# Gathers of the output stage released by the stores of the blocks in use, and the last two gate units split on VectorE

**Trace summary.** The page is one execution under the profiler, slowest core; times in us unless marked ns, Lnnn a source line. Parts: engine busy times, 40 slices in busy tenths (PEclk is TensorE's granted clock), DMA queues, the critical chain, the costliest instruction groups (busy, mean ns, idle before and its releaser), DMA issues. The chain is left out here.

```text
span 1788.1 us, 26258 instructions
## 1 busy us (share of the span) xinstructions
PE 1679.0 (94%) x10034; PEld 1384.6 (77%) x10035; DVE 906.0 (51%) x991; ACT 592.5 (33%) x1017; POOL 410.8 (23%) x285
## 2 busy tenths in 40 slices
PE   7999999999999989999989999997899999996997
PEld 7878888877877767777878887885777777784786
DVE  5202777202134137742899226224768889941674
ACT  5211222231111136642344335113544443443332
POOL 1011111111211101003200121000356565652330
PEclk9999999999999999999789999998999999998999
DMA  6211222323456312017865434234767778733452
GB/s 224 78 54 60 80 79 80 107 84 115 133 182 191 103 66 66 28 52 241 255 198 140 165 124 139 82 95 172 253 219 271 274 285 305 283 129 141 142 188 94
DMA packets 117130, 267.17 MB, mean 149 GB/s; under 512 B 13027, under 2 KB 60851, under 8 KB 117036
## 3 DMA queue, kind: packets, MB, share of 16 engines
q1 hardware_dynamic: 101068, 211.08, 36.0%
q0 software_dynamic: 8320, 30.43, 5.2%
q10 hardware_dynamic: 7648, 24.35, 3.8%
HBM read 194.27 MB, written 71.55 MB: 149 GB/s over the span
## 5 line engine op out<-in xcount | busy, mean ns | idle before, releaser
L2224 DVE TENSOR_TENSOR ex_wlo<-ex_raw,ex_whi 128x1024 fp32r<-128x1024 f32 x102 | 162.2, 1591 | 10.6 <-ACT ex_whi L2218 7.3
L2802 PE MATMUL rt_p<-ex_whi,ex_xh 128*128 x280 | 113.6, 406 | 15.6 <-DVE ex_wlo L2224 8.9
L2220 DVE CAST ex_whi<-ex_raw 128x1024 fp32r<-128x1024 f32 x96 | 107.8, 1123 | 40.3 <-DMA ex_raw<-experts 36.6
L271 PE MATMUL rest_p<-hi_h,whi_in 128*128 128x512 f32 (+1 forms) x480 | 121.2, 361 | 0.0
L271 PE MATMUL rest_p<-lo_h,whi_in 128*128 128x512 f32 (+1 forms) x480 | 119.6, 357 | 0.0
L271 PE MATMUL rest_p<-hi_h,wlo_in 128*128 128x512 f32 (+1 forms) x480 | 119.6, 357 | 0.0
L2804 PE MATMUL rt_p<-ex_whi,ex_xl 128*128 x280 | 109.9, 392 | 0.0
L2803 PE MATMUL rt_p<-ex_wlo,ex_xh 128*128 x280 | 109.7, 392 | 0.0
L271 PEld LDWEIGHTS rest_p<-hi_h,whi_in 128*128 128x128 f32 x480 | 79.7, 188 | 21.6 <-issue 7.6
L945 POOL TENSOR_TENSOR wlo_in<-wraw_in,whi_in 128x1024 fp32r<-128x1024 f32 x18 | 43.9, 2439 | 227.4 <-ACT whi_in L908 227.3
L914 ACT ACTIVATE rest_out<-rest_p 128x1024 f32<-128x1024 f32 x20 | 20.5, 1026 | 214.2 <-PE rest_p L271 210.6
(11 more groups left out here) (415 smaller groups left out, 3992.2 us busy)
## 6 DMA issues: line engine op xcount, KB each, us to landing
ex_raw<-experts SPq DMA_DIRECT2D x96, 512.0 KB, 6.2
wraw_in<-units SPq DMA_DIRECT2D x36, 512.0 KB, 4.2
y_slots<-ex_y ACTq DMA_DIRECT2D x35, 512.0 KB, 4.1
rest<-rest_out SPq DMA_DIRECT2D x20, 640.0 KB, 5.6
scan_e<-erow SPq DMA_DIRECT2D x32, 256.0 KB, 4.8
xtok<-conv_tok SPq DMA_DIRECT2D x10, 640.0 KB, 3.4
z_x<-x SPq DMA_DIRECT2D x10, 512.0 KB, 4.0
ao_gate<-rest SPq DMA_DIRECT2D x8, 640.0 KB, 5.9
```

Source lines behind the costliest of these rows:

```text
L271: mm = pe.matmul(out[:, n, 0:size], w[:, kk, :], h[:, kk, c:c + size], start=(kk == 0 and w is whi and h is hi), stop=(kk == ktiles - 1 an ...
L2220: eng.tensor_copy(self.hi[:, e % 2, n, :], self.raw[e % 2][:, n, :]).then_inc(self.w_hi[n], 1)
L2224: eng.tensor_tensor(self.lo[:, e % 2, n, :], self.raw[e % 2][:, n, :], self.hi[:, e % 2, n, :].bitcast(F32), ALU.subtract).then_inc(self.w ...
L2802: pe.matmul(gu[s][:, :], xh[s][:, kk, :], hi, start=(kk == 0), stop=False)
```

**Old kernel.**

- time, median of 3 (range): 1792.2 us (1790.76 to 1797.99)
- time of the profiled execution: 1789.94 us
- its span: 1788.1 us
- granted TensorE clock, mean of the span: 0.974
- PE busy (share): 1679.0 us (94%)
- DVE busy (share): 906.0 us (51%)
- ACT busy (share): 592.5 us (33%)
- POOL busy (share): 410.8 us (23%)

**Task.**

```python
x = x + mixed @ P['w_out'][i]
x = x + hier_moe(rmsnorm(x, P['g_ffn'][i]), ...)      # two of 16 experts for each token
x = x + jax.nn.sigmoid(rmsnorm(x, P['g_ple'][i]) @ P['w_ple_gate'][i]) * (p[i] @ P['w_ple_proj'][i])
return rmsnorm(x, P['g_final'])
```

**Patch.** SyncE fills the last block of `y_slots` early from `x1` (a defined value for it), and ScalarE's own store of that block waits for this. VectorE computes from the routing how often each of the two store semaphores has been raised when the blocks in use are stored. GpSimd loads these two counts into registers and waits on them ahead of the gathers of tiles 0 to 3; the waits for all 35 stores move to just ahead of the gather of tile 4. Units 6 and 7 are split wholly on VectorE (ScalarE made the high part before), and the second half of `combine(1)` moves behind the norm of tile 0.

```diff
+            sp.dma_start(d["y_slots"][(NBLK - 1) * P:NBLK * P, :], k.x1[:, 0, :]).then_inc(ew.last_filled, 16)
             for t in range(NT):
                 sp.wait_ge(pp_copied, t + 1)
...
             dve.tensor_copy(r.token[:, :], pp[0][:, 160:160 + NBLK]).then_inc(token_set, 1)
+
+            dve.tensor_copy(r.n_used[:, :], upto[:, N_EXP - 1:N_EXP]).then_inc(ew.used_step, 1)
+            dve.wait_ge(ew.used_step, 1)
+            dve.tensor_scalar(r.half[:, :], r.n_used[:, :], 1, None, ALU.logical_shift_right).then_inc(ew.used_step, 1)
+            dve.wait_ge(ew.used_step, 2)
+            dve.tensor_scalar(r.stores[:, 1:2], r.half[:, :], 16.0, 16.0, ALU.mult, ALU.add)
+            dve.tensor_tensor(r.half[:, :], r.n_used[:, :], r.half[:, :], ALU.subtract).then_inc(ew.used_step, 1)
+            dve.wait_ge(ew.used_step, 3)
+            dve.tensor_scalar(r.stores[:, 0:1], r.half[:, :], 16.0, 16.0, ALU.mult, ALU.add).then_inc(ew.used_step, 1)
             for n in range(6):
                 ew.split_lo(dve, 0, n)
...
             y_copy(NBLK - 1, 0)
+            act.wait_ge(ew.last_filled, 16)
             store(NBLK - 1, 0)
...
-    def split_hi(self, act, n):
-        act.wait_ge(self.w_in[n - 6], 16)
-        act.activation(self.hi[n][:, :], self.raw[n][:, :], ACT.Copy).then_inc(self.w_hi, 1)
-
-    def split_lo(self, eng, n):
-        eng.wait_ge(self.w_hi, n - 5)
-        eng.tensor_tensor(self.lo[n][:, :], self.raw[n][:, :], self.hi[n][:, :].bitcast(F32), ALU.subtract).then_inc(self.w_lo, 1)
+    def split(self, dve, n):
+        dve.wait_ge(self.w_in[n - 6], 16)
+        dve.tensor_copy(self.hi[n][:, :], self.raw[n][:, :]).then_inc(self.w_hi, 1)
+        dve.wait_ge(self.w_hi, n - 5)
+        dve.tensor_tensor(self.lo[n][:, :], self.raw[n][:, :], self.hi[n][:, :].bitcast(F32), ALU.subtract).then_inc(self.w_lo, 1)
...
                 sp.wait_ge(y_in[n][0], 16)
+            sp.wait_ge(y_stored[0], 8 * (NBLK + 1) + 16)
             final.load(sp)
...
-            pool.wait_ge(y_stored[0], 8 * (NBLK + 1) + 16)
-            pool.wait_ge(y_stored[1], 8 * (NBLK - 1) + 16)
+            pool.wait_ge(ew.used_step, 4)
+            pool.wait_ge(ew.last_filled, 16)
+            counts = [pool.value_load(r.stores[0:1, s:s + 1], min_val=16, max_val=8 * (NBLK + 1) + 16) for s in range(2)]
+            for s in range(2):
+                pool.wait_ge(y_stored[s], counts[s])
+                pool.sem_inc(used_stored, 1)
+            pool.wait_ge(used_stored, 2)
+
+            pool.wait_ge(ew.w_used[3], NBLK + 2)
             gather(0)
             gather(1)
             norm.root(pool, 0)
             gather(2)
             norm.root(pool, 1)
             for t in range(NT + 1):
+                if t == 1:
+
+                    pool.wait_ge(y_stored[0], 8 * (NBLK + 1) + 16)
+                    pool.wait_ge(y_stored[1], 8 * (NBLK - 1) + 16)
                 if t + 3 < NT:
                     gather(t + 3)
...
-            for n in (6, 7):
-                w.split_hi(act, n)
             square(0)
...
-            w.split_lo(dve, 6)
-            w.split_lo(dve, 7)
+            w.split(dve, 6)
+            w.split(dve, 7)
             combine(0)
+            combine(1, (0,))
             norm.scale(dve, 0)
-            combine(1)
             norm.apply(dve, 0, x[:, 0, :], xn[0][:, :])
+            combine(1, (1,))
             norm.scale(dve, 1)
```

More of the change, by code:

```diff
@@ L2160, in __init__ @@
         self.token = k.at("slot_token", [P, NBLK], I32, O_KEEP + 384)
+        self.n_used = k.at("blocks_used", [P, 1], I32, O_KEEP + 768)
+        self.half = k.at("blocks_half", [P, 1], I32, O_KEEP + 800)
+        self.stores = k.at("stores_used", [P, 2], I32, O_KEEP + 832)
 class ExpertWeights:
@@ L2178, in __init__ @@
         self.w_used = k.sems(None, *(f"ex_w_used{n}" for n in range(6)))
+        self.used_step, self.last_filled = k.sems(None, "blocks_used_step", "last_block_filled")
         self.x = [k.at(f"ex_x{s}", [P, D], F32, o) for s, o in enumerate((O_X, O_X + 4096, O_W + 27 * 4096, O_W + 28 * 4096))]
@@ L2942, in stage_output @@
         p_in = k.sems(ctx, "pg_p_in0", "pg_p_in1", "pg_p_in_last")
-        combined, part, turned, hi_s, lo_s = k.sems(ctx, *(f"cm_{n}" for n in ("combined", "part", "turned", "hi", "lo")))
+        combined, part, turned, hi_s, lo_s, used_stored = k.sems(ctx, *(f"cm_{n}" for n in (
+            "combined", "part", "turned", "hi", "lo", "used_stored")))
         tile_done, sig, gated, added, stored = k.sems(ctx, "pg_tile", "pg_sig", "pg_gated", "pg_added", "pg_stored")
@@ L3067, in _, with combine @@
         def _(dve):
-            def combine(t):
-                for n, view in enumerate((first, second)):
+            def combine(t, ways=(0, 1)):
+                for n in ways:
+                    view = (first, second)[n]
                     dve.wait_ge(y_in[n][t % 2], 16 * (t // 2 + 1))
@@ L3158, in build @@
         m_hi, m_lo = split_pair(k, "m")
-        x1 = k.at("x1", [P, NT, D], F32, O_R2)
+        x1 = k.x1 = k.at("x1", [P, NT, D], F32, O_R2)
         r = Routing(k)
```

**Outcome.** Change in run time: -0.29%.

| | before | after |
|---|---|---|
| time, median (range) of 20 runs each | 1793.72 us (1790.76 to 1798.42) | 1788.31 us (1780.99 to 1796.05) |
| ratio after to before, 95% interval | | 0.9971 (0.9959 to 0.9982) |
| time of the profiled execution | 1789.94 us | 1783.18 us |
| its span | 1788.1 us | 1781.1 us |
| PE busy | 1679.0 us | 1677.9 us |

The kernel became 0.29% faster, about 5.2 us; some 9 us were forecast. Executions of one kernel differ by 8 to 20 us, while single terms here are 1 to 3 us. Inside the traces they can be told apart, if times count from a fixed event ahead of the stage: the SiLU of the last block (block 34), at 1625.60 us in the trace before and at 1623.72 us in the one after. There is one trace of each kernel, so a difference of a few tenths of a us is not shown to be more than chance.

What follows compares the result with a forecast made beforehand. The output stage was taken as TensorE-bound, its start held by the store-to-norm chain. Gain 9.8 - 0.5 - 0.4, about 9 us, against likely 0.5 us for fill and counting: 1783 us, range 1779 to 1788.5.

Steps and rivals of the forecast that it cites:

- The end moves with the first gate product: Output stage, from about 1660 us: TensorE is busy without a gap in most stretches, so the end moves as far as that product.
- The counted wait costs nothing: Ahead of the first gathers: some 28 of 35 blocks in use, their stores landed long before 1630 us, so no cost.
- The first gather goes out 9.8 us earlier: GpSimd, idle for 11.06 us before the change, issues it at about 1632.2 us instead of 1641.96 us.
- VectorE's splits: Splits on VectorE before the gathers' landing: they fit in its idle time, with no cost counted.
- the way from GpSimd's last memset to the gather: GpSimd has nothing else to do from 1630.90 us on; the first gather goes out at about 1632.2 us.
- the register loads and the small waits: GpSimd ahead of the first gather: loading two counts and the small waits remain, about 1 to 1.5 us as an estimate.
- The gathers' neighbours cost 0.5 us: Last store and load of the norm's gain now share the DMA queues with the gathers, which may cost 0.5 us.
- The forecast's own way to a slower kernel: Fill delays transfers around 1250 us, first gathers colliding with last store lose most lead: about 1794 us; slower by over 0.5%: 0.05.
- The new order of the combines costs perhaps 0.4 us: Half of combine(1) behind tile 0's norm helps tile 0 but not tile 1: no gain, perhaps 0.4 us lost.
- The early fill and the counting cost 0.5 us: Fill adds 512 KB where DMA share is 0.98, five tiny VectorE steps precede the first experts' splits: 0 to 2 us.

**Why the gain was real, but about half of the forecast.**

The main cause: the released gathers do end the wait, and bring 6 to 7 us. With only the waits for all 35 stores put back the kernel took 1795.57 us, against 1788.31 us with the change and 1793.72 us before it; behind the last block's SiLU the two traces differ by 7.1 us. Of this, the rest of the change takes about 2 us back by the traces, which the times do not resolve. Some 9 us were forecast, and 5.2 us came. Two terms were too good by about the same amount: the first gather went out 2.6 us later than forecast, and what is moved beside the first gathers cost 2.3 us more.

- **The end moves with the first gate product.** Right in the main. In the trace the product began 3.6 us earlier, counted from the last block's SiLU. From its start to the end of the span 129.1 us passed before and 127.6 us after, so 1.5 us more came behind it. Before, TensorE waited 0.9 us once for a normed tile there, and the first 5 us from the product's first instruction ran at a granted clock of 0.73 against 0.82 after. With the full waits put back there is a wait of 0.8 us and a clock of 0.73 again, and the stretch takes 129.0 us. No run isolates the two, but an estimate from them fits all eight traces to within 0.2 us: 127.6 us, plus the wait, plus 5 us times what the clock lacks to 0.82 (over the eight the clock is 0.56 to 0.82, the wait 0 to 0.9 us, the stretch 127.6 to 129.1 us). By it about 0.9 of the 1.5 us are the wait and about 0.45 us the clock.

- **The counted wait costs nothing.** Right. About 28 blocks were expected in use, there were 30, and no wait for their stores shows in the trace.

- **The first gather goes out 9.8 us earlier.** The mechanism was right and the size too large: 7.2 us (9.18 against 16.36 us after the SiLU). This is one step that failed: VectorE's splits, said to fit into idle time and put at nothing, take 1.35 us of it. VectorE was idle, but GpSimd was not. Its last subtraction took 1.65 us instead of 0.72 us beside a split, and the memset behind it 0.64 us instead of 0.10 us; they took 0.72 and 0.10 us again, with the gather out 1.35 us earlier, when the splits began behind them. The Trainium skill, page "SBUF — State Buffer", section "Who interferes with whom", says that the two engines share a port pair as an exclusive lock, taken also by a VectorE operation with two SBUF inputs against a GpSimd operation that reads SBUF, and held by whoever starts first. The trace agrees for the subtraction: the split began at 1627.94 us and ran to 1629.17 us, the subtraction was in flight from 1628.10 us and ended at 1629.75 us. The rest is the way from GpSimd's last memset to the gather, forecast at 1.3 us (1630.90 to 1632.2 us) and measured at 2.41 us. With constants in place of the loaded counts 0.77 us of it were left, and the chain of the kernel before already has 0.76 us between the last store's landing and the gather, which the forecast left out; the register loads and the small waits take the other 1.6 us, against the 1 to 1.5 us forecast.

- **The gathers' neighbours cost 0.5 us.** This is the other step that failed. They cost 2.8 us: from the issue of tile 0's second gather to its combine 8.07 us passed, against 5.25 us before. Without the last store and with the gain (512 KB that the norm of tile 0 needs) loaded later it was 5.11 us; without the store alone 7.39 us, with the later gain alone 7.72 us. The old wait had kept the gathers behind both (the gain's load was issued at 1635.54 us, 6.4 us ahead of the first gather); releasing them put 1 MB more beside them, while the DMA engines moved 288 to 306 GB/s in all those stretches. Until the landing 2.37 MB were moved instead of 1.55 MB. The Trainium skill, page "DMA: Bandwidth & Descriptors", section "Issuing engines are not separate DMA queues", says that transfers started by ScalarE, SyncE and GpSimd run on the same 16 engines and interleave. These three have three different issuers, and the trace agrees. It lists them on three queues, so what they share is the engines and not, as the forecast has it, the queues. The forecast's own way to a slower kernel, that the gathers give back most of their lead in such a collision, came in part: 2.8 of 7.2 us.

- **The new order of the combines costs perhaps 0.4 us.** The size came out, the reason did not. From the combine of tile 0 to the transposes of tile 1 it took 9.32 us before, 9.63 us after and 9.96 us with all waits put back. But the 0.3 and 0.6 us more are what VectorE waited for tile 1's first gather (0.32 and 0.65 us), whose combine now stands right behind tile 0's. Where that gather was in, the new order took the same as the old: 9.34 us with the splits later and 9.33 us without the last store.

- **The early fill and the counting cost 0.5 us.** No cost was found, and none so small could be. From the first load of the stage that holds the fill to the first block's SiLU 51.1 us passed before and 48.9 us after; over the seven traces with the fill it was 48.8 to 52.5 us.

The sum at the first product, from the traces: 7.18 us from the issue, less 2.82 us at the landing, less 0.31 us for the wait on tile 1's first gather, less 0.41 us since the transposes of tile 1 took 1.97 instead of 1.56 us, is 3.64 us; the forecast for it was about 9 us. Those transposes ran at a granted clock of 0.50 (0.65 before), after TensorE had stood idle for 3.45 us (1.75 us before); the forecast has no term for them. With the 1.5 us behind the product it is 5.1 us, beside 5.2 us by the ratio. That the two agree so well is partly luck: single executions differ by far more.

**What to carry to other kernels.**

A wait that is taken away had also kept transfers apart. Before crediting its whole length, list what will move in the same stretch, and work out the landing from all those bytes at the rate that such a stretch already shows, not from the latency that the transfer had alone. Here that rate lay between 258 and 309 GB/s over the eight traces, so it gives the landing to about a fifth. And an idle VectorE is no free place for work while GpSimd is on the chain: see which of GpSimd's operations would run beside that work.

**What the runs showed of the hardware that was not expected.**

Collisions of transfers did not add up: 0.5 MB of neighbour lengthened the landing of a gather by 2.3 to 2.6 us, and a second 0.5 MB only by 0.4 to 0.7 us more. With one neighbour, 0.2 to 0.3 MB more of the other gathers was moved before the landing too. The landing also depends on when the neighbours come: with the gathers issued 3.1 us earlier (constant counts) and both neighbours there it took 9.84 us.

Two register loads on GpSimd, with their waits, took 1.6 us. Part of it, 0.51 us, is one instruction (POOLq L3011 at 1630.52 us in the chain of the kernel after).

The exclusive use by GpSimd and VectorE works both ways. Where GpSimd's subtraction began first, it kept its 0.73 us, and VectorE's split took longer instead. In the kernel with constant counts it shows:

```profile
1631.97 1.68 DVE L2917 TENSOR_TENSOR pg_lo<-pg_raw,pg_hi 128x1024 fp32r<-128x1024 f32 x1
```

The same split takes 1.23 us where GpSimd does not stand in its way.
